# Last feed forward: plain products for the first two blocks, another order of weight sums and splits, new quarters, down's first data sooner

**Trace summary.** How to read it: one execution, slowest core, us unless ns; L and a number is a source line. 1 busy time by engine, 2 the same in 40 slices (tenths; PEclk the granted TensorE clock), 3 DMA queues, 4 the chain that set the end, 5 groups by cost and what they waited for, 6 DMA issues and landing times. The chain is left out here.

```text
span 2907.9 us, 51098 instructions
## 1 busy us (share of the span) xinstructions
PE 2752.3 (95%) x19629; PEld 2648.2 (91%) x19629; DVE 1465.1 (50%) x3042; ACT 810.6 (28%) x1566; POOL 664.1 (23%) x435
## 2 busy tenths in 40 slices
PE   8999999999999998999989989989879999998998
PEld 8999999999889986999958778889879999998998
DVE  6323333332567629999815667564664434444232
ACT  5111111111333325222214656311332222222111
POOL 0112221112200012212231222321233333343010
PEclk9999999999999999999999999999989999998999
DMA  4111111111133231333372253253202222235221
GB/s 133 44 44 43 50 56 52 43 43 36 37 126 92 84 83 37 96 133 117 102 188 80 53 183 99 84 159 115 81 30 67 66 74 79 66 100 184 85 78 57
DMA packets 258263, 245.65 MB, mean 84 GB/s; under 512 B 29250, under 2 KB 229858, under 8 KB 257986
## 3 DMA queue, kind: packets, MB, share of 16 engines
q1 hardware_dynamic: 247810, 213.23, 24.3%
q10 hardware_dynamic: 6336, 18.88, 1.7%
q0 software_dynamic: 3968, 11.54, 1.5%
HBM read 184.16 MB, written 59.43 MB: 84 GB/s over the span
## 5 line engine op out<-in xcount | busy, mean ns | idle before, releaser
L1619 PE MATMUL ff_acc<-ff_rooms,rear_branches 128*128 128x264 f32 x1232 | 357.7, 290 | 54.3 <-DVE rear_plain L1403 41.2
L1621 PE MATMUL ff_acc<-ff_rooms,rear_branches 128*128 128x264 f32 x1232 | 354.5, 288 | 0.0
L97 PE MATMUL ff_gu<-front_hhi,over_whi 128*128 128x384 f32 (+1 forms) x1056 | 339.9, 322 | 1.0 <-DVE front_hlo L608 0.7
L99 PE MATMUL ff_gu<-front_hhi,over_wlo 128*128 128x384 f32 (+1 forms) x1056 | 338.7, 321 | 0.0
L98 PE MATMUL ff_gu<-front_hlo,over_whi 128*128 128x384 f32 (+1 forms) x1056 | 338.6, 321 | 0.0
L1619 PEld LDWEIGHTS ff_acc<-ff_rooms,rear_branches 128*128 128x128 f32 x1232 | 237.0, 192 | 58.5 <-issue 46.9
L350 POOL TENSOR_TENSOR over_wlo<-over_hand,over_whi 128x1024 fp32r<-128x1024 f32 x62 | 149.2, 2428 | 579.5 <-ACT over_whi L444 578.6
L1621 PEld LDWEIGHTS ff_acc<-ff_rooms,rear_branches 128*128 128x128 f32 x1232 | 237.2, 193 | 0.0
L664 DVE TENSOR_TENSOR ff_prod<-ff_silu,ff_gu 128x384 f32<-128x384 f32 (+1 forms) x66 | 34.4, 521 | 398.0 <-ACT ff_silu L449 398.0
L97 PE MATMUL sel_proj<-front_hhi,proj_sel_whi 128*128 128x384 f32 (+1 forms) x672 | 215.5, 321 | 0.8 <-PEq L69 0.8
L98 PE MATMUL sel_proj<-front_hlo,proj_sel_whi 128*128 128x384 f32 (+1 forms) x672 | 215.5, 321 | 0.0
(11 more groups left out here) (497 smaller groups left out, 7087.4 us busy)
## 6 DMA issues: line engine op xcount, KB each, us to landing
scratch_feat<-sel_stage ACTq DMA_DIRECT2D x32, 528.0 KB, 2.7
proj_sel_raw<-in_w_in SPq DMA_DIRECT2D x28, 512.0 KB, 3.7
scratch_hidden<-ff_stage SPq DMA_DIRECT2D x22, 528.0 KB, 3.4
over_hand<-in_ffn_w_gate SPq DMA_DIRECT2D x22, 512.0 KB, 3.7
over_hand<-in_ffn_w_up SPq DMA_DIRECT2D x22, 512.0 KB, 3.7
over_hand<-in_ffn_w_down SPq DMA_DIRECT2D x22, 512.0 KB, 3.2
ff_raw<-in_ffn_w_gate SPq DMA_DIRECT2D x20, 512.0 KB, 4.6
ff_raw<-in_ffn_w_up SPq DMA_DIRECT2D x20, 512.0 KB, 5.9
```

The source lines that it names most:

```text
L97: nc.tensor.matmul(out, w_hi, x_hi, start=first, stop=False)
L99: return nc.tensor.matmul(out, w_lo, x_hi, start=False, stop=last)
L1619: nc.tensor.matmul(out, hi[:, w], x_hi, start=fresh, stop=False, skip_group_check=True)
L1621: last = nc.tensor.matmul(out, lo[:, w], x_hi, start=False, stop=(k == Q - 1), skip_group_check=True)
```

**Old kernel.**

| what | value |
| --- | --- |
| median of 3 runs | 2907.68 us |
| profiled execution, its own time | 2909.6 us |
| its span | 2907.9 us |
| granted TensorE clock, mean | 0.98 |
| TensorE busy | 2752.3 us (95%) |
| VectorE busy | 1465.1 us (50%) |
| ScalarE busy | 810.6 us (28%) |
| GpSimd busy | 664.1 us (23%) |
| first gate or up product of the last feed forward starts | 2095.2 us |
| last gate or up product starts (line 1619) | 2615.2 us |

**Reference program.**

```python
D_MODEL, D_FF = 1024, 2816          # 1024 prompt tokens and 8 * 4 sample tokens, 1056 together

def _swiglu(x, w_gate, w_up, w_down):
    return (jax.nn.silu(x @ w_gate) * (x @ w_up)) @ w_down
...
    x = x + merged @ w_out                                                      # "merge"
    x = x + 0.5 * _swiglu(_rms_norm(x, ffn2_norm), ffn2_w_gate, ffn2_w_up, ffn2_w_down)   # last feed forward
```

**Change tried.**

- Blocks 0 and 1 are computed by the 8 plain half products, in the order of token quarters (both halves of quarter pair 0 first, then pair 1), without sums of weights or activations; the merge no longer forms their weight sums, and VectorE scales the first piece of x there.
- The two lanes of a quarter pair are now neighbouring token quarters of one half (`q * HALF_T + h * LANE`), where they were the same quarter of both halves.
- From round 2 on: GpSimd and ScalarE split the raw weights first and the sums after them, and the load of block r + 2 is issued in round r after these first two splits of block r + 1, where the load of block r + 1 was issued after all four splits of block r.
- In the last round the first hidden values and down weights are read, rounded and split; the reads of the kept x come after them.
- The idle products at the start are 14 instead of 28.

Cut to its core, the diff is:

```diff
+        EARLY_DEPTH_HALF = ((0, 0), (1, 0), (0, 1), (1, 1))
+
+        def early_plain(i, q):
+            return tokens(xT, *EARLY_DEPTH_HALF[i], q)
...
+        LAST_ROUND = [("hidden", 0), ("hidden", 1), ("down", 0), ("down", 1), ("hidden", 2), ("hidden", 3), ("down", 2), ("down", 3),
+                      ("hidden", 4), ("hidden", 5), ("down", 4), ("down", 5), ("hidden", 6), ("hidden", 7), ("hidden", 8),
+                      ("down", 6), ("down", 7), ("down", 8), ("down", 9)]
...
+            def load_next(r):
+                sp.wait_ge(w_lo_done, 4 * r - 2)
+                load_weights(r + 2)
...
-                else:
-                    sp.wait_ge(w_lo_done, 4 * (r - 1))
-                    load_weights(r + 1, r)
+                if not (isinstance(r, int) and r > NFF - 3):
+                    load_next(r)
+                if not (isinstance(r, int) and r == NFF - 1):
...
             for n in range(2):
-                sp.wait_ge(hidden_stored[n], 16 * (NFF // 2 - n))
-            for k in range(6):
-                load_down(k)
-            for k in range(2):
+                sp.wait_ge(hidden_stored[n], 16 * ((DEPTH + 1 - n) // 2))
+            for kind, n in LAST_ROUND:
+                (load_hidden if kind == "hidden" else load_down)(n)
+            store(NFF - 1, 4 * NFF, 1)
+            for n in range(2):
+                sp.wait_ge(hidden_stored[n], 16 * (NFF // 2))
+            for k in range(9, DEPTH):
                 load_hidden(k)
-            store(NFF - 1, 4 * NFF, 1)
-            for k in range(DEPTH):
-                if k >= 2:
-                    load_hidden(k)
-                if k + 6 < SLOTS_B:
-                    load_down(k + 6)
-                if k == 2:
-                    sp.wait_ge(done[6], 2 * NFF)
-                    sp.wait_ge(hidden_stored[1], 16 * (NFF // 2))
-                    for d in range(KD):
-                        sp.dma_start(x2(d), x_kept[:, d, :]).then_inc(x_in, 16)
+                if k == 9:
+                    for j in range(10, SLOTS_B):
+                        load_down(j)
+            sp.wait_ge(done[6], 2 * (NFF - 2))
+            for d in range(KD):
+                load_x(d)
...
-                for n, (place, count, src) in enumerate(((0, 2, raw[:, 0, :]), (3, 2, end.waiting(parity, 3, 2)),
-                                                         (5, 2, end.waiting(parity, 5, 2)), (2, 1, raw[:, 1, 512:UNIT]))):
+                for n, (place, count, src) in enumerate(((0, 2, raw[:, 0, :]), (2, 1, raw[:, 1, 512:UNIT]),
+                                                         (3, 2, end.waiting(parity, 3, 2)), (5, 2, end.waiting(parity, 5, 2)))):
                     pool.wait_ge(w_hi_done, base + n + 1)
                     if n == 1:
                         pool.wait_ge(formed, base + 4)
...
+                last = isinstance(r, int) and r == NFF - 1
+                if not (isinstance(r, int) and r == 2):
+                    gate2(r - 1)
                 keep_p0(r, parity)
...
+                if not last:
+                    high(r + 1, 1 - parity, (0, 1))
                 gate1(r, parity)
...
-                if isinstance(r, int) and r == 2:
-                    high(2, 0, (2, 3))
-                if not (isinstance(r, int) and r == NFF - 1):
-                    high(r + 1, 1 - parity, range(4))
+                if not last:
+                    high(r + 1, 1 - parity, (2, 3))
...
+            def form_t(q):
+                b11, b21, b12, b22 = (early_plain(i, q) for i in range(4))
+                t2 = side_plain(3, q)
+                dve.wait_ge(end.scaled, 4 * q + 4)
+                dve.wait_ge(early_lo_done, 4 * q + 4)
+                nc.vector.tensor_tensor(b11, b12, b11, ALU.subtract).then_inc(t_made, 1)
+                dve.wait_ge(t_made, 4 * q + 1)
+                nc.vector.tensor_tensor(t2, b22, b11, ALU.subtract).then_inc(t_made, 1)
+                nc.vector.tensor_tensor(b12, b22, b12, ALU.subtract).then_inc(t_made, 1)
+                dve.wait_ge(t_made, 4 * q + 2)
+                nc.vector.tensor_tensor(b21, b21, t2, ALU.subtract).then_inc(t_made, 1)
...
+            early_product(0, 1)
+            form_t(0)
+            for n in range(2, 7):
+                t_low(0, n)
+            form_t(1)
+            for n in range(2, 4):
+                t_low(1, n)
+            form(2, 0)
+            early_product(1, 0)
+            for n in range(4, 6):
+                t_low(1, n)
+            early_product(1, 1)
+            t_low(1, 6)
...
+                last = isinstance(r, int) and r == NFF - 1
+                if not (isinstance(r, int) and r == 2):
+                    gate2(r - 1, 1 - parity)
+                    if not last:
+                        form(r + 1, 1 - parity)
                 for lane in range(2):
                     take_sum2(r, parity, lane)
-                if first:
-                    form(2, 0, (1,))
+                    if last:
+                        hidden_low(lane)
...
+                if isinstance(r, int) and r == 2:
+                    form(3, 1)
...
+            def chain(out, w_hi, w_lo, x_hi, x_lo, fresh, stop):
+                for k in range(Q):
+                    w = slice(k * P, (k + 1) * P)
+                    nc.tensor.matmul(out, w_hi[:, w], x_hi[:, k, :], start=fresh and k == 0, stop=False, skip_group_check=True)
+                    nc.tensor.matmul(out, w_hi[:, w], x_lo[:, k, :], start=False, stop=False, skip_group_check=True)
+                    last = nc.tensor.matmul(out, w_lo[:, w], x_hi[:, k, :], start=False, stop=stop and k == Q - 1,
+                                            skip_group_check=True)
+                return last
...
+                place = ((0, 1, 0, 1), (5, 2, 5, 2))[up][i]
+                second = i // 2
...
+                last = chain(acc[:, 4 * second + 2 * up + lane, 0:LANE], end.high(lane, place), end.low(lane, place), early_hi(i, q),
+                             early_lo(i, q), i in (0, 2), i in (1, 3))
...
+            idle_products(nc, acc[:, 7, 0:P], ident, 14)
+            for i in range(4):
+                pe.wait_ge(early_lo_done, i + 1)
+                for up in range(2):
+                    for lane in range(2):
+                        early(0, i, up, lane)
+            for up in range(2):
+                for i in (0, 1, 2, 3) if up == 0 else (0, 2, 1, 3):
+                    if up == 0:
+                        pe.wait_ge(early_lo_done, 4 + i + 1)
+                    for lane in range(2):
+                        early(1, i, up, lane)
...
+            def save_last_x(q):
+                sp.wait_ge(out_added, 22 if q == 0 else 24)
+                for m in (KD - 2, KD - 1):
+                    cols = slice(q * HALF_T, (q + 1) * HALF_T)
+                    sp.dma_start(x_kept[:, m, cols], xT[:, m, cols]).then_inc(end.x_saved[1 + q], 16)
...
             def end_lo(f):
-                for n, (place, count, src) in enumerate(((0, 2, end.waiting(f, 0, 2)), (3, 2, end.waiting(f, 3, 2)),
-                                                         (5, 2, end.waiting(f, 5, 2)), (2, 1, end_raw[:, 512:UNIT]))):
-                    dve.wait_ge(end.formed, 4 * f + 4)
-                    dve.wait_ge(end.hi_done, 4 * f + n + 1)
+                for n, (place, count, src) in enumerate(((0, 2, end.waiting(f, 0, 2)), (5, 1, end_raw[:, 0:512]),
+                                                         (2, 1, end_raw[:, 512:UNIT]))):
+                    dve.wait_ge(end.hi_done, 3 * f + n + 1)
                     nc.vector.tensor_tensor(end.low(f, place, count), src, end.high(f, place, count), ALU.subtract
                                             ).then_inc(end.lo_done, 1)
...
+            dve.wait_ge(end.gain_in, 16)
+            dve.wait_ge(end.x_saved[0], 64)
+            dve.wait_ge(refined, 4)
+            for k in range(KD // 2):
+                last = nc.vector.scalar_tensor_tensor(xT[:, k, 0:LANE], xT[:, k, 0:LANE], end.gain[:, k:k + 1], end.root[:, 0:LANE],
+                                                      ALU.mult, ALU.mult)
+            last.then_inc(end.scaled, 1)
             last_gather(5)
...
```

More of the change, by code:

```diff
@@ L985, in last_feed_forward, with tokens, room, side_hi @@
         sum2, sum3 = (x.rearrange("p (l c) -> p l c", l=2) for x in (sum2, sum3))
[L987 to L1003, removed]
+        def tokens(x, depth, h, q):
+            return x[:, depth * Q:(depth + 1) * Q, q * HALF_T + h * LANE:q * HALF_T + (h + 1) * LANE]
+        def room(x, n, q):
+            return x[:, n, 0:Q * HALF_T].rearrange("p (k c) -> p k c", k=Q)[:, :, q * LANE:(q + 1) * LANE]
+        def side_hi(n, q):
+            return room(rooms, n, q)
+        def side_lo(n, q):
+            if n in (0, 1, 3):
+                return room(rooms, {0: 7, 1: 8, 3: 9}[n], q)
+            return tokens(end.xT_low, *{2: (0, 0), 4: (0, 1), 5: (1, 0), 6: (1, 1)}[n], q)
+        def side_plain(n, q):
```

(212 more changed lines are left out.)

252 lines of the change are left out of this document (85 added, 167 removed).

**Estimate beforehand.** TensorE was taken as the bound, though not a full one, in the last feed forward's loop. Terms -39 - 10 - 3 - 8 - 8 + 5.9 + 3 (small new waits) = -59 us gave 2849 us, range 2832 to 2871 us.

**Effect.** Faster: a run takes 2.6% less time than it did.

The changed kernel takes 2834.13 us (median of 4 runs, 2830.01 to 2836.68) against 2908.8 us for the kernel before beside it: a ratio of 0.9741 (95% interval 0.9724 to 0.9758), 74.7 us less. The span of the profiled execution went from 2907.9 to 2833.6 us. All medians here are of a kernel's fast runs: one of the four runs with only the load moved took 6137.31 us, more than twice its other three, and is left out.

The account below looks back on a forecast made before the run.

Parts of the forecast that it names:

- the loop gets back nearly all of the 41.2 us of waits for VectorE's addition: Loop of the last feed forward: TensorE's 41.2 us of waits nearly all return, less about 2 us for a new wait.
- good 2 us a round: Loop: the time TensorE was said to wait each round for VectorE's addition, 41.2 us in all.
- the load was late because it waited for all splits of the block before: Loop: weight load issued only after all splits; issued after two, now first, weights should arrive about half a round ahead.
- 48 more products cost 5.9 us: Two first blocks: 8 products instead of 7, 48 more matmuls at 0.1225 us, +5.9 us.
- other waits fall by 10 us: Gate and up: without activation sums for a product, the other 13.1 us of waits fall to some 3 us.
- the first product starts 3 us sooner: Start of gate and up: first product about 3 us sooner, since its scaling is done in the merge.
- 8 us of clock: Two stretches with long waits, granted clock 0.90: some 10 us lost there, 8 us taken back.
- 8 us at the start of down: Start of the down product: of 11.9 us waits, 8 us saved by reading and splitting its data during the last round.
- the loop's term: Loop: -39 us in the sum, from nearly all of 41.2 us of waits less about 2 us in round 2.

**Why the prediction was right, and where it was not.**

The main cause: the weight load no longer stands behind the store of the hidden values in SyncE's queue. With this load alone moved in the kernel before, the time fell by 42.9 us (2914.91 to 2872.05 us), more than half of the measured 74.7 us. With the load alone moved back in the changed kernel, 40.4 us were lost (2834.13 to 2874.55 us), 35.5 us by the ratios, each to the kernel before beside it.

- **Predicted: the loop gets back nearly all of the 41.2 us of waits for VectorE's addition. Right.** The 31.6 us of it in rounds 3 to 20 went to nothing, and so did the 9.6 us of round 2, where two other waits of 0.5 to 0.6 us stand now. In each round TensorE's fourth product waited for this addition, and the predicted "good 2 us a round" was an average over both: the 18 rounds had 1.6 to 2.6 us each.
- **Predicted: the load was late because it waited for all splits of the block before, and comes sooner since the two splits that read the raw weights are now first. Wrong in what held the load.** In the trace of the kernel before, the splits were over at 2390.95 us and the load was issued at 2397.05 us; it waited in its queue for the store, and the store for the block's last values. With the old order of splits and only the load moved ahead of the store, a round of the loop took 20.44 us, where the whole change has 20.45 us. With the load made to wait for all four splits but kept ahead of the store the changed kernel took 2834.62 us, as fast as with two; with the new order of splits kept and the load put behind the store it took 2874.55 us. The order of the splits is worth nothing in the loop; at most the 4 us of round 2 (26.1 against 22.0 us) that the runs' spread hides. The size came out because either reading frees the same waits.
- **Predicted: 48 more products cost 5.9 us, other waits fall by 10 us. Right in kind, too small.** Blocks 0 and 1 went from 58.2 to 46.9 us with the extra products in them, so some 17 us were saved there. Waits of 13.1 us went away, and the granted clock there rose from 0.90 to 1.00. With the load and down's first data both put back as they were in the changed kernel, 25.3 us of its gain were left (2916.61 to 2891.32 us), 23 us by the ratio. Which of the plain products, the new quarters and the earlier scaling gave how much of that was not tried apart.
- **Predicted: the first product starts 3 us sooner. Not seen in the profiled execution, and too much at best.** It came 216.1 us after the merge's first TensorE instruction, before 215.9 us. From the end of the merge's last product it took 10.25 us, before 10.02 us: the sums of squares started after a gap of 3.80 us where it had been 2.88 us, and the 28 records of idle products took 4.81 us at a granted clock of 0.50, where 56 had taken 6.42 us at 1.00. In the trace of the kernel with only down's first data put back, which has the same code here, the clock stayed at 1.00, the 28 records took 3.29 us, and the same stretch took 7.81 us, 2.2 us less than before. Three more traces of the new code lie between 9.44 and 10.30 us, and one more of the old code at 11.65 us, so one execution of each does not settle the size. The gap of 3.80 us stands in all five traces of the new code: the scaling moved into the merge (1.70 us from 2090.87 us) runs on VectorE right ahead of the last addition of squares (2092.49 us), for which the sums wait.
- **Predicted: 8 us of clock. The term that was mis-sized.** It was taken from the two windows of 0.90 alone. From 2100 to 2600 us alone the granted clock of the kernel before was short of full by 17 us in sum, and by another 10 us (0.80 over 50 us) at the start of down; after the change all these windows show 1.00. Not all of it is gain, as TensorE waited in part of it. In rounds 3 to 21 it nearly is: the load alone shortened them by 42.0 us (430.5 to 388.5 us), of which 31.6 us were waits and about 7 us the clock missing in the windows from 2200 us on (0.93, 0.96 and 0.97 in three of them); 3 us stay unaccounted for.
- **Predicted: 8 us at the start of down. Too small for the stage, near right for the whole.** The down stage alone got 20.2 us shorter, of which 11.9 us were waits; beside the 8.3 us left stand the 10 us of clock that were missing there. The last round paid 4.3 us for it, since VectorE's splits stand between the additions. With down's first data read and split after the last round again, the changed kernel took 2847.19 us, so the part is worth 13 us, or 9 us by the ratios.

The sum was -59 us and came out at -75 us, just inside the range of 2832 to 2871 us: the waits were read rightly from the rows, the clock that comes back with them was not, and that the loop's term came out although its cause was misread was luck. The Trainium skill, "TensorE: Matmul & The Clock Gate", section "What's actually happening", says that the clock follows how busy TensorE has been of late; the windows agree: 0.90 where TensorE was busy 38.6 of 50 us, 1.00 where 50.

**What to carry to other kernels.**

Before asking what a late load waits for, look at what stands ahead of it in the queue that issues it: a store that waits for the end of a block holds every load behind it. Here moving the load ahead of it, with a buffer free to take it, gave back the whole wait. When waits on TensorE are counted, add the granted clock that is missing in the same windows: here it was 17 us beside 54.3 us of waits, part of it while TensorE waited anyway. Work put between two steps of the critical chain has to be costed at its length there, beside what the other engines do, not at its length alone: VectorE's splits of 128x384 took 2.4 to 2.6 us in the last round, beside GpSimd's, and 0.56 us where GpSimd was idle.

**What the runs showed of the hardware that was not expected.**

VectorE's subtraction or addition of two operands in SBUF took three to over four times as long while GpSimd was splitting. The first sum of the weights (128x512) took 2.19 us in the kernel before, where GpSimd's split of 2.39 us began 0.75 us ahead of it, and 0.69 us in the changed kernel, where GpSimd was idle. First GpSimd and VectorE before, then VectorE after:

```profile
2380.00 2.39 POOL L1230 TENSOR_TENSOR rear_branches<-ff_raw,rear_branches 128x1024 fp32r<-128x1024 f32 x1 [12.84 <-ACT rear_branches L1277]
```

```profile
2380.75 2.19 DVE L1450 TENSOR_TENSOR rear_plain<-ff_raw 128x512 f32<-128x512 f32 x1 [7.25 <-DMA ff_raw<-in_ffn_w_up]
```

```profile
2374.63 0.69 DVE L1476 TENSOR_TENSOR rear_plain<-ff_raw 128x512 f32<-128x512 f32 x1
```

So the late load cost twice: the sums came after the data, and then the first of them ran into the split of the same data. The 1.50 us by which that sum was longer is nearly all of the 1.58 us that TensorE then waited in this round; that the collision alone made most of the wait is an estimate from these rows, and no run separated the two. In the last round of the changed kernel the first two splits of hidden values took 2.58 and 2.40 us, beside six of GpSimd's in a row, and one of the same size took 0.56 us later, where GpSimd was idle:

```profile
2547.31 15.72 POOL L1246 TENSOR_TENSOR ff_rooms<-ff_rooms_plain,ff_rooms 128x1024 fp32r<-128x1024 f32 x6 [18.10 <-ACT ff_rooms L1343]
```

```profile
2597.96 0.56 DVE L1486 TENSOR_TENSOR rear_branches<-rear_plain,rear_branches 128x384 fp32r<-128x384 f32 x1 [1.53 <-ACT rear_branches L1348]
```

The additions with one operand in PSUM in between kept their 0.42 us. This agrees with the Trainium skill, "SBUF — State Buffer", section "Who interferes with whom": a VectorE instruction with two SBUF inputs contends with a GpSimd instruction that reads SBUF, while one with at most one SBUF input does not, outside the modes that use both ports.
